# Sums of squares for the later norms: one matmul a block in place of four, the remaining adds on GpSimd, placed two output tiles later

## The chip, the cores and the metric

The kernel runs on the eight cores of one Trainium2 chip. Each core takes one sequence of the batch (2048 positions, 1024 channels) and computes the whole trunk on it; the cores exchange nothing. The metric is device time in microseconds of the slowest core.

## The reference

Two layers, each with two RMS norms, and a final norm. What matters here is the norm and where it stands:

```python
def rms_norm(x, g):
    y = x * lax.rsqrt(jnp.mean(x * x, axis=-1, keepdims=True) + EPS)
    return y * g

def hybrid_layer(x, ...):
    h = rms_norm(x, norm1)
    z = h @ w_in                       # 1024 -> 5120
    ...                                # SSM, convolution and pooling branches, gates
    x = x + merged @ w_out             # 1024 -> 1024
    h = rms_norm(x, norm2)
    x = x + (silu(h @ w_gate) * (h @ w_up)) @ w_down    # hidden 2816
    return x

# two layers, then rms_norm(x, final_norm)
```

So there are five norms: 0 (start of layer 0), 1 (between w_out and the feed-forward part of layer 0), 2 (start of layer 1), 3 (as 1, in layer 1) and 4 (the final one).

## The kernel before

Activations lie transposed: channels on the partitions, 512 positions along the free dimension. x is a float32 buffer of 4 blocks of positions by 8 tiles of 128 channels; a tile is 128x512.

The mean over channels is taken on TensorE: a constant 128x128 matrix holding 1/1024 (ONESB) is multiplied with tiles of squares, so that every partition of the result holds the sum. For one norm n and one block b the steps are:

- `square(n, b, kt)`: ScalarE squares tile kt of x into SQ[kt] (bfloat16). There is one SQ buffer of eight tiles for all blocks, so the first square of a block waits until the sum of the block before has been read (`prev_stat`).
- For a block that is `paired` (norms 1 to 4, but not the last block of norm 4), GpSimd adds the odd tile of squares onto the even one, in place, four adds a block (L859).
- `stat(n, b)`: TensorE sums the tiles of squares into one PSUM bank (through `chain`, L922): four matmuls for a paired block, eight otherwise. ScalarE then takes a logarithm (L1290) and an exponential (L1293), which gives the reciprocal root.
- `apply(n, b)`: VectorE multiplies the eight tiles of x by gain and root (L1452): into H, or in norm 4 into x itself, from which SP stores the block.

A hand-written list, `course()`, gives one order of steps; each engine walks through it and does its own part of each step, so that the list is the order of every engine's queue. Waits between engines are on semaphores. The steps that fill x are `w_out` (norms 1 and 3; blocks in the order 3, 0, 1, 2) and the last third of `down` (norms 2 and 4; blocks in the order 0 to 3). For each block they make eight output tiles `dp`, each a chain of eight matmuls on TensorE into one of eight PSUM banks, which are taken in turn, and an addition into x on VectorE (L1452 for w_out, L1449 for down). Squares of a block stand in the list next to its tiles; `stat` and `apply` of the block before stand behind tile `dp == 1`. In norms 1 and 3 the last block's `stat` stands among the first feed-forward products (`up`, two chains of eight matmuls each); in norm 2 it stands in the next layer, behind the four products `u` of block 0, which use banks 4 to 7 only, and whose results ScalarE copies out (L1301) and sends on by eight DMAs that it issues itself (L1310). In norm 4 it stands at the end of the program.

GpSimd's queue also issues the weight loads (L865), each behind the step that frees its slot; during the last block of `w_out` four such loads stand among its squares. SP's queue issues the spill of x to DRAM (between the layers) and the stores, behind `stat` and `apply` of the block.

Of the kernel before, what the change touches and what calls it, by code (L numbers as in the profile page):

```python
# [8 lines left out]
ALU = mybir.AluOpType  # L9
# [4 lines left out]
ORD = (3, 0, 1, 2)  # L14
NB = 4
KT = 8
# [43 lines left out]
def slot_no(l, kind, i, again=False):  # L60

    at = [n for n, (ll, _, k, j) in enumerate(LOADS) if (ll, k, j) == (l, kind, i)]
    return at[-1] if again else at[0]


def course():


    out = []

    def put(*what):
        out.append(what)

    def freed(n, *key):

        if n + NSLOT < len(LOADS):
            put("load", n + NSLOT, key)

    def step(g, n=1):
        for _ in range(n):  # L80
            for what in next(g, ()):
                put(*what)
# [120 lines left out]
    for l in range(NL):  # L203
# [171 lines left out]
        for k, b in enumerate(ORD):  # L375
            for dp in range(8):
                put("w_out", l, b, dp)
                if dp == 1 and k:
                    put("stat", 2 * l + 1, ORD[k - 1])
                    put("apply", 2 * l + 1, ORD[k - 1])  # L380
                if dp == 1:
                    put("square", 2 * l + 1, b, 0)
                if dp:
                    put("square", 2 * l + 1, b, dp)
                if k == 3 and dp % 2:
                    freed(slot_no(l, "wo", dp // 2), "w_out", l, b, dp)
        gen = iter(())
        for ci, (f0, nf) in enumerate(FCHUNKS):
            fi = 0
            if ci == 0:  # L390
                for f in range(2):
                    for b in ORD[:3]:
                        put("up", l, ci, f, b)
                        if f == 0 and b == ORD[0]:
                            put("stat", 2 * l + 1, ORD[3])
                            put("apply", 2 * l + 1, ORD[3])
                if l + 1 < NL:
                    gen = prep(l + 1, iter(()))
                for f in range(2):
                    put("up", l, ci, f, ORD[3])  # L400
                    freed(slot_no(l, "f", f0 + f), "upu", l, ci, f, ORD[3])
                fi = 2
            while fi < nf:
                for b in range(NB):
                    put("up", l, ci, fi, b)
                    step(gen)
                freed(slot_no(l, "f", f0 + fi), "upu", l, ci, fi, 3)
                fi += 1
            if ci < 2:
                for b in range(NB):  # L410
                    for dp in range(8):
                        put("down", l, ci, b, dp)
                for s in range(nf // 2):
                    freed(slot_no(l, "d", f0 // 2 + s), "down", l, ci, 3, 7)
        drain(gen)
        for b in range(NB):
            for dp in range(8):
                put("down", l, 2, b, dp)
                if dp == 1 and b:
                    put("stat", 2 * l + 2, b - 1)  # L420
                    put("apply", 2 * l + 2, b - 1)
                    put("spill" if l + 1 < NL else "store", b - 1)
                if dp == 1:
                    put("square", 2 * l + 2, b, 0)
                if dp:
                    put("square", 2 * l + 2, b, dp)
        for s in range(FCHUNKS[2][1] // 2):
            freed(slot_no(l, "d", FCHUNKS[2][0] // 2 + s), "down", l, 2, 3, 7)
# [31 lines left out]
def build_once(table):  # L460
# [33 lines left out]
    def at(name, shape, dt, off):  # L494
        return nc.alloc_sbuf_tensor_at(name, [128] + list(shape), dt, offset=off)

    COLS = at("cols_s", [NCOL], F32, o_const)
    ONESB = at("onesb", [128], BF16, o_const + 1472)
# [51 lines left out]
    SQ = at("sq", [8, 512], BF16, o_rb)  # L550
# [21 lines left out]
    ps = nc.alloc_psum_tensor("ps", [128, 8, 512], F32)  # L572

    order = course()
    P, A, V, G = (Tally(nc, name, 1, table) for name in ("pe_done", "act_done", "dve_done", "pool_done"))
    DS = {}

    def ds(name):

        if name not in DS:  # L580
            DS[name] = Tally(nc, "d_" + name, 16, table)
        return DS[name]
# [7 lines left out]
    def slot(n):  # L590
        return SLOT[n % NSLOT]
# [8 lines left out]
    def paired(n, b):  # L600

        return n > 0 and (n, b) != (4, 3)
# [234 lines left out]
    def gpsimd(e):  # L837
        def begin():
            e.dma_start(out=IDENT[:, :], in_=d_ident[:, :]).then_inc(ds("ident").sem, ds("ident").tick())
            e.memset(ZT[:, :], 0.0).then_inc(G.sem, G.tick("zt"))  # L840

        def x_first():
            for n in range(NSLOT):
                t = ds("slot%d" % n)
                if n % 2 == 0:
                    b = (0, 1, 3)[n // 2]
                    e.wait_ge(ds("x%d_3" % b).sem, ds("x%d_3" % b).at(0))
                e.dma_start(out=slot(n)[:, :], in_=d_w[LOADS[n][0], LOADS[n][1]]).then_inc(t.sem, t.tick(n))

        def k_zero():  # L850
            t = ds("k_zero")
            e.wait_ge(G.sem, G.at("zt"))
            for i in range(0, 8, 2):
                e.dma_start(out=s_k[:, i:i + 2].rearrange("p i j t -> p (i j) t"), in_=ZT[:, :]).then_inc(t.sem, t.tick())

        def square(n, b, kt):
            if paired(n, b) and kt % 2:
                e.wait_ge(A.sem, A.at("square", n, b, kt))
                e.tensor_tensor(out=SQ[:, kt - 1], in0=SQ[:, kt - 1], in1=SQ[:, kt], op=ALU.add  # L859
                                ).then_inc(G.sem, G.tick("pair", n, b))  # L860

        def load(n, key):
            t = ds("slot%d" % (n % NSLOT))
            e.wait_ge(P.sem, P.at(*key))
            e.dma_start(out=slot(n)[:, :], in_=d_w[LOADS[n][0], LOADS[n][1]]).then_inc(t.sem, t.tick(n))  # L865

        def pt_in(l):
            t = ds("ptaps")
            e.wait_ge(V.sem, V.at("apply", 2 * l, 3))
            if l:  # L870
                e.wait_ge(ds("spill3").sem, ds("spill3").at())
            e.dma_start(out=PT[:, :], in_=d_pt[:, :]).then_inc(t.sem, t.tick(l))

        def uc_pad(l):
            if l:
                e.wait_ge(P.sem, P.at("down", 0, 2, 3, 7))
            else:
                for i in range(2):
                    e.wait_ge(ds("tab%d" % i).sem, ds("tab%d" % i).at(l, i))
            e.memset(UC[:, :, :, 0:2], 0.0).then_inc(G.sem, G.tick("uc_pad", l))  # L880

        def hc_pad(l):
            if l:
                for kk in (5, 6, 7):
                    e.wait_ge(ds("turn_c%d" % (kk % 4)).sem, ds("turn_c%d" % (kk % 4)).at(kk))
                    e.wait_ge(ds("turn_s%d" % (kk % 4)).sem, ds("turn_s%d" % (kk % 4)).at(kk))
            else:
                e.wait_ge(A.sem, A.at("k1", 0, 1))
                e.wait_ge(V.sem, V.at("k0", 0, 1))
            e.memset(HC[:, :, :, 0:4], 0.0).then_inc(G.sem, G.tick("hc_pad", l))  # L890

        parts = dict(begin=begin, k_zero=k_zero, x_first=x_first, square=square, load=load, pt_in=pt_in, uc_pad=uc_pad, hc_pad=hc_pad)
        for what, *at in order:
            if what in parts:
                parts[what](*at)
# [3 lines left out]
    def tensor(e):  # L899
        ring = dict(of=tuple(range(8)), turn=0, at=[0] * 8, tile=[None] * 8)  # L900

        def take(i, key):

            had, ring["tile"][i], where[key] = ring["tile"][i], key, i
            ring["turn"] += 1
            ring["at"][i] = ring["turn"]
            return had

        def oldest():
            return min(ring["of"], key=lambda i: ring["at"][i])  # L910

        def read_out(had):

            t = A if had in A.known else V
            return t.sem, t.at(*had)
# [4 lines left out]
        def chain(out, pairs):  # L920
            for k, (a, b) in enumerate(pairs):
                ins = e.matmul(out, lhsT=a, rhs=b, start=k == 0, stop=k == len(pairs) - 1)  # L922
            return ins

        def stat(n, b):
            i = oldest()
            had = take(i, ("stat", n, b))
            if had:
                e.wait_ge(*read_out(had))
            if n == 0 and b == 0:  # L930
                e.wait_ge(V.sem, V.at("ones"))
            e.wait_ge(A.sem, A.at("square", n, b, 7))
            if paired(n, b):
                e.wait_ge(G.sem, G.at("pair", n, b))
            chain(ps[:, i], [(ONESB[:, :], SQ[:, kt]) for kt in range(0, KT, 2 if paired(n, b) else 1)]).then_inc(P.sem, P.tick("stat", n, b))

        def proj(key, n, m, b, h_of=None, slot_new=False):
            i = oldest()
# [962 lines left out]
```

## Time and profile before

| what | us |
|---|---|
| two timed runs | 2049.54 and 2387.17 |
| their median | 2218.35 |
| the profiled execution | 2046.0 |
| its span, first to last instruction, slowest core | 2044.1 |
| spans of the eight cores | 2034.1 to 2044.1 |
| TensorE busy (share of the span) | 1949.7 (95%) |
| VectorE | 997.5 (49%) |
| ScalarE | 629.8 (31%) |
| GpSimd | 156.1 (8%) |

Times within the profile are of its slowest core, counted from the span's start. Busy shares are averages over stages; matmuls of one chain overlap in the pipeline, so the time that a chain takes is read from the starts of the next instructions, not from the sum of durations. In a timeline row the first number is the start, the second the time to the end of the merged group, and the bracket at its end the idle time of that engine before it and what ended it.

### The profile page before, as it was taken

What the parts mean: (1) busy time and instruction counts of PE and PEld (TensorE: products, weight loads), DVE (VectorE), ACT (ScalarE), POOL (GpSimd) and SP (SyncE); (2) the same over time, 40 slices, a digit from 0 to 9 for tenths busy, and PEclk for the clock granted to TensorE, in tenths of its full rate; (3) what the DMA queues carried; (4) which work ended last, traced back from release to release, by engine and by line L of the source; (5) the groups of instructions that cost most, each with busy time, mean ns of one, the idle gap of its engine ahead of it and who ended that gap; (6) DMA issues with size and microseconds to landing.
All of it is one profiled execution on the core that took longest, in us unless ns stands there. A gap on an engine that the chain in (4) does not pass through costs nothing.

```text
span 2044.1 us, 29196 instructions; the slowest of 8 cores (2034.1 to 2044.1 us)
## 1 busy us (share of the span) xinstructions
PE 1949.7 (95%) x10484; PEld 885.4 (43%) x10484; DVE 997.5 (49%) x1437; ACT 629.8 (31%) x1040; POOL 156.1 (8%) x226
## 2 busy tenths in 40 slices
PE   4798999999999999999999999999999999999996
PEld 1344444444444444444444444444444444444442
DVE  6789564444554445431453886444446223133236
ACT  6423672222333102221232258222224110101123
POOL 1001000000220000000220000000012000000011
PEclk9899999999999999999999999999999999999998
DMA  9558541212432124232266684212242220312203
GB/s 231 139 95 145 122 103 30 42 25 38 144 61 43 31 42 74 63 73 42 83 203 121 139 163 88 61 21 42 42 145 42 42 42 6 67 32 52 32 10 165
DMA packets 80107, 160.52 MB, mean 79 GB/s; under 512 B 17632, under 2 KB 50784, under 8 KB 77152
## 3 DMA queue, kind: packets, MB, share of 16 engines
q0 software_dynamic: 22352, 80.19, 22.9%
q1 hardware_dynamic: 55056, 77.41, 12.6%
q8 instruction: 88, 1.44, 0.3%
q10 hardware_dynamic: 2560, 1.05, 0.3%
q14 instruction: 51, 0.42, 0.1%
HBM read 195.68 MB, written 27.39 MB: 109 GB/s over the span
## 4 chain that ended last, share of the span: by engine, by line
PE 84%; DVE 7%; ACT 3%; issue 3%; ACTq 1%; POOL 1%; DMA 1%; DVEq 0%; SPq 0%; POOLq 0%
PE ps L922 80%; DVE tmp L1449 2%; DVE h L1452 2%; PE ps L1081 2%; ACTq L1310 1%; POOL sq L859 1%; ACT sq L1281 1%; DVE tmp L1673 1%; PE ps L1061 1%; DVE x L1452 1%; DVE hprev L1449 0%; DVE gt L1449 0%; DMA slot<-wts 0%; PE ps L1028 0%; ACT rs L1290 0%
## 5 line engine op out<-in xcount | busy, mean ns | idle before, releaser
L922 PE MATMUL ps<-h,slot 128*128 128x512 bf16 x5376 | 1205.3, 381 | 14.9 <-DVE h L1452 6.6
L922 PEld LDWEIGHTS ps<-h,slot 128*128 128x128 bf16 x5376 | 526.5, 98 | 654.9 <-issue 30.8
L1449 DVE TENSOR_TENSOR actb<-ps,sgf 128x512 bf16<-128x512 f32 x176 | 121.5, 691 | 416.1 <-PE ps L922 396.3
L922 PE MATMUL ps<-actb,slot 128*128 128x512 bf16 x1408 | 305.9, 379 | 0.0
L1431 ACT ACTIVATE sgf<-ps 128x512 f32<-128x512 f32 x176 | 105.0, 597 | 629.0 <-PE ps L922 622.5
L1452 DVE SCALAR_TENSOR_TENSOR acc<-gt,ps 128x512 f32<-128x512 f32 x180 | 123.4, 687 | 238.2 <-PE ps L922 235.4
L1424 ACT ACTIVATE gt<-ps,hb 128x512 f32<-128x512 f32 x192 | 131.1, 687 | 333.1 <-PE ps L922 333.1
L922 PEld LDWEIGHTS ps<-actb,slot 128*128 128x128 bf16 x1408 | 137.8, 98 | 166.1
L865 POOL DMA_DIRECT2D slot<-wts x144 | 76.4, 533 | 1561.3 <-PE ps L922 1392.8
L1449 DVE TENSOR_TENSOR x<-ps,x 128x512 f32<-128x512 f32 x192 | 129.8, 688 | 130.4 <-PE ps L922 130.4
L1281 ACT ACTIVATE sq<-x 128x512 bf16<-128x512 f32 x160 | 94.1, 624 | 122.9 <-DVE x L1452 64.1
L1452 DVE SCALAR_TENSOR_TENSOR h<-x,cols_s,rs 128x512 bf16<-128x512 f32 x128 | 94.3, 806 | 64.3 <-ACT rs L1293 64.3
L922 PE MATMUL ps<-mg,slot 128*128 128x512 bf16 x512 | 113.5, 383 | 5.1 <-DVE mg L1452 5.1
L922 PE MATMUL ps<-g,slot 128*128 128x512 bf16 x384 | 94.0, 379 | 0.0
L859 POOL TENSOR_TENSOR sq<-sq 128x512 bf16<-128x512 bf16 x60 | 71.4, 1190 | 190.3 <-ACT sq L1281 189.5
L922 PEld LDWEIGHTS ps<-mg,slot 128*128 128x128 bf16 x512 | 50.4, 99 | 67.2 <-issue 8.3
L922 PE MATMUL ps<-yb,slot 128*128 128x512 bf16 x256 | 65.7, 379 | 1.0 <-DVE acce L1452 1.0
L922 PE MATMUL ps<-po,wpr 128*128 128x512 bf16 x256 | 65.7, 379 | 0.0
L922 PE MATMUL ps<-sq,onesb 128*128 128x512 bf16 x100 | 28.2, 418 | 37.8 <-ACT sq L1281 31.2
L1081 PE MATMUL ps<-hc,slot 128*32 128x512 bf16 x1152 | 63.7, 379 | 0.0
L922 PEld LDWEIGHTS ps<-g,slot 128*128 128x128 bf16 x384 | 37.3, 98 | 46.0 <-issue 1.7
L1452 DVE SCALAR_TENSOR_TENSOR x<-ps,x 128x512 f32<-128x512 f32 x64 | 41.2, 681 | 29.0 <-PE ps L922 29.0
(138 smaller groups left out, 1035.8 us busy)
## 6 DMA issues: line engine op xcount, KB each, us to landing
slot<-wts POOLq DMA_DIRECT2D x150, 512.0 KB, 6.4
x<-xT SPq DMA_DIRECT2D x16, 512.0 KB, 17.7
x<-xT SPq DMA_DIRECT2D x4, 2048.0 KB, 17.7
x_mid<-x SPq DMA_DIRECT2D x4, 2048.0 KB, 6.9
x<-x_mid SPq DMA_DIRECT2D x4, 2048.0 KB, 16.9
outT<-x SPq DMA_DIRECT2D x4, 2048.0 KB, 6.4
uc<-stg SPq DMA_DIRECT2D x64, 64.0 KB, 6.3
hc<-stg SPq DMA_DIRECT2D x32, 128.0 KB, 3.1
```

The lines of the kernel that those rows point to most:

```text
L859: e.tensor_tensor(out=SQ[:, kt - 1], in0=SQ[:, kt - 1], in1=SQ[:, kt], op=ALU.add).then_inc(G.sem, G.tick("pair", n, b))
L865: e.dma_start(out=slot(n)[:, :], in_=d_w[LOADS[n][0], LOADS[n][1]]).then_inc(t.sem, t.tick(n))
L922: ins = e.matmul(out, lhsT=a, rhs=b, start=k == 0, stop=k == len(pairs) - 1)
L1061: t = e.matmul(halves(ps[32 * gg:32 * gg + 32, k + b]), lhsT=PT[:, POOL_TILES.index(pool_tile(m, b, a))], rhs=taps(UC, 2, 4 * m + gg, a), ...
L1081: t = e.matmul(halves(ps[32 * gg:32 * gg + 32, i]), lhsT=w[:, (n % 64) * 32:(n % 64) * 32 + 32], rhs=taps(HC, 4, 4 * gg + m, a), start=a = ...
L1281: e.activation(out=SQ[:, kt], in_=X[:, b, kt], func=AF.Square).then_inc(A.sem, A.tick("square", n, b, kt))
L1310: e.dma_start(out=to, in_=of).then_inc(t.sem, t.tick())
L1424: e.activation(out=GT[i % 8][:, :], in_=ps[:, bank("gate", l, j, b, k)], func=AF.Tanh, bias=HB[:, l, k * 8 + j:k * 8 + j + 1], scale=0.5). ...
L1431: e.activation(out=SGF[len(sg) % 2][:, :], in_=ps[:, bank("upg", l, ci, fi, b)], func=AF.Silu).then_inc(A.sem, A.tick("upg", l, ci, fi, b))
L1449: return e.tensor_tensor(out=out, in0=a, in1=b, op=op)
L1452: return e.scalar_tensor_tensor(out=out, in0=a, scalar=s, in1=b, op0=op0, op1=op1)
L1673: e.tensor_tensor_scan(out=TMP[:, 2 * i + 1, q4], data0=rb, data1=TMP[:, 2 * i, q4], initial=0.0, op0=ALU.mult, op1=ALU.add).then_inc(V.se ...
```

## The change

For a paired block GpSimd now adds the eight tiles of squares to one: after each odd tile the pair as before, after tiles 3 and 7 the two pairs of four, and after tile 7 the two fours. That is seven adds a block in place of four. Each of the later adds waits for GpSimd's own adds before it. `stat` then does one matmul for a paired block. In the list, `stat` and `apply` of the block before, the spill or store that goes with them, and the first squares of a block stand behind tile `dp == 3` instead of `dp == 1`; the squares of tiles 0 to 3 follow there together. In norms 1 and 3 the last block's `stat` stands behind the second `up` step instead of the first. Norm 2's last `stat` and norm 4's last stay where they are.

```diff
         for k, b in enumerate(ORD):
             for dp in range(8):
                 put("w_out", l, b, dp)
-                if dp == 1 and k:
+                if dp == 3 and k:
                     put("stat", 2 * l + 1, ORD[k - 1])
                     put("apply", 2 * l + 1, ORD[k - 1])
-                if dp == 1:
-                    put("square", 2 * l + 1, b, 0)
-                if dp:
+                if dp == 3:
+                    for kt in range(3):
+                        put("square", 2 * l + 1, b, kt)
+                if dp > 2:
                     put("square", 2 * l + 1, b, dp)
...
                         put("up", l, ci, f, b)
-                        if f == 0 and b == ORD[0]:
+                        if f == 0 and b == ORD[1]:
                             put("stat", 2 * l + 1, ORD[3])
                             put("apply", 2 * l + 1, ORD[3])
...
                 put("down", l, 2, b, dp)
-                if dp == 1 and b:
+                if dp == 3 and b:
                     put("stat", 2 * l + 2, b - 1)
                     put("apply", 2 * l + 2, b - 1)
                     put("spill" if l + 1 < NL else "store", b - 1)
-                if dp == 1:
-                    put("square", 2 * l + 2, b, 0)
-                if dp:
+                if dp == 3:
+                    for kt in range(3):
+                        put("square", 2 * l + 2, b, kt)
+                if dp > 2:
                     put("square", 2 * l + 2, b, dp)
...
         def square(n, b, kt):
-            if paired(n, b) and kt % 2:
-                e.wait_ge(A.sem, A.at("square", n, b, kt))
-                e.tensor_tensor(out=SQ[:, kt - 1], in0=SQ[:, kt - 1], in1=SQ[:, kt], op=ALU.add
-                                ).then_inc(G.sem, G.tick("pair", n, b))
+            if not paired(n, b) or kt % 2 == 0:
+                return
+            e.wait_ge(A.sem, A.at("square", n, b, kt))
+            e.tensor_tensor(out=SQ[:, kt - 1], in0=SQ[:, kt - 1], in1=SQ[:, kt], op=ALU.add).then_inc(G.sem, G.tick())
+            for w in (2, 4):
+                if (kt + 1) % (2 * w) == 0:
+                    lo = kt + 1 - 2 * w
+                    e.wait_ge(G.sem, G.n)
+                    e.tensor_tensor(out=SQ[:, lo], in0=SQ[:, lo], in1=SQ[:, lo + w], op=ALU.add
+                                    ).then_inc(G.sem, G.tick("pair", n, b))
...
-            chain(ps[:, i], [(ONESB[:, :], SQ[:, kt]) for kt in range(0, KT, 2 if paired(n, b) else 1)]).then_inc(P.sem, P.tick("stat", n, b))
+            chain(ps[:, i], [(ONESB[:, :], SQ[:, kt]) for kt in range(0, KT, KT if paired(n, b) else 1)]).then_inc(P.sem, P.tick("stat", n, b))
```

## Rows read from the trace of the kernel before

**Rows 1.** The page, busy time of each engine, share of the span, instructions.
```profile
PE 1949.7 (95%) x10484; PEld 885.4 (43%) x10484; DVE 997.5 (49%) x1437; ACT 629.8 (31%) x1040; POOL 156.1 (8%) x226
```

**Rows 2.** GpSimd's adds, line 859: duration ns min/median/max, first and last start.
```profile
L859 POOL TENSOR_TENSOR sq<-sq x60: 1147/1155/1356, 528.2 to 2014.1; 128x512 bf16<-128x512 bf16 x60
```

**Rows 3.** TensorE's waits: us in total, times, longest us.
```profile
PE ps L922 <- POOL sq L859: 6.5, 6, 1.2
```

**Rows 4.** Timeline of norm 4, from the first sum to the third.
```profile
1984.67 1.03 PE L922 MATMUL ps<-sq,onesb 128*128 128x512 bf16 x4
...
1985.83 1.28 ACT L1290 ACT_TABLE_LOAD   x1 [2.93 <-PE ps L922]
...
2000.68 1.02 PE L922 MATMUL ps<-sq,onesb 128*128 128x512 bf16 x4 [1.17 <-POOL sq L859]
...
2001.54 13.98 PE L922 MATMUL ps<-actb,slot 128*128 128x512 bf16 x64
2001.85 0.69 ACT L1290 ACTIVATE rs<-ps,epsc 128x512 f32<-128x512 f32 x1 [2.62 <-PE ps L922]
...
2003.17 1.13 ACT L1281 ACTIVATE sq<-x 128x512 bf16<-128x512 f32 x2
2003.37 6.29 DVE L1452 SCALAR_TENSOR_TENSOR x<-x,cols_s,rs 128x512 f32<-128x512 f32 x8 [3.06 <-ACT rs L1293]
2004.44 1.35 POOL L859 TENSOR_TENSOR sq<-sq 128x512 bf16<-128x512 bf16 x1 [3.91 <-ACT sq L1281]
2009.58 3.67 DVE L1449 TENSOR_TENSOR x<-ps,x 128x512 f32<-128x512 f32 x6
2010.35 3.62 ACT L1281 ACTIVATE sq<-x 128x512 bf16<-128x512 f32 x6 [6.04 <-DVE x L1449]
2011.71 3.55 POOL L859 TENSOR_TENSOR sq<-sq 128x512 bf16<-128x512 bf16 x3 [5.92 <-ACT sq L1281]
...
2015.41 1.02 PE L922 MATMUL ps<-sq,onesb 128*128 128x512 bf16 x4
```

**Rows 5.** Applies, line 1452, min/median/max ns: block with one add beside, then without.
```profile
L1452 DVE SCALAR_TENSOR_TENSOR x<-x,cols_s,rs x8: 739/740/1642, 2003.4 to 2008.9; 128x512 f32<-128x512 f32 x8
L1452 DVE SCALAR_TENSOR_TENSOR x<-x,cols_s,rs x8: 743/744/750, 2018.1 to 2022.7; 128x512 f32<-128x512 f32 x8
```

**Rows 6.** Timeline of the last, unpaired block: applies ahead of it, and its sum.
```profile
2018.09 5.39 DVE L1452 SCALAR_TENSOR_TENSOR x<-x,cols_s,rs 128x512 f32<-128x512 f32 x8 [1.78 <-ACT rs L1293]
...
2028.46 1.89 PE L922 MATMUL ps<-sq,onesb 128*128 128x512 bf16 x8 [1.67 <-ACT sq L1281]
```

**Rows 7.** Timeline from norm 2's third sum into layer 1.
```profile
1035.87 1.02 PE L922 MATMUL ps<-sq,onesb 128*128 128x512 bf16 x4
...
1054.93 5.68 ACTq L1310 DMA_DIRECT2D ud<-stg  x8
...
1060.78 0.69 ACT L1290 ACTIVATE rs<-ps,epsc 128x512 f32<-128x512 f32 x1 [5.93 <-PE ps L922]
...
1061.61 8.79 PE L922 MATMUL ps<-h,slot 128*128 128x512 bf16 x40 [1.41 <-ACT rs L1290]
```

**Rows 8.** Timeline of norm 1, its third and last sum, and GpSimd between them.
```profile
571.16 1.02 PE L922 MATMUL ps<-sq,onesb 128*128 128x512 bf16 x4
...
583.33 0.57 POOL L865 DMA_DIRECT2D slot<-wts  x1
583.92 1.17 POOL L859 TENSOR_TENSOR sq<-sq 128x512 bf16<-128x512 bf16 x1
...
586.92 1.02 PE L922 MATMUL ps<-sq,onesb 128*128 128x512 bf16 x4 [0.92 <-POOL sq L859]
```

**Rows 9.** Timeline of TensorE behind three of its waits.
```profile
56.93 5.30 PE L922 MATMUL ps<-h,slot 128*128 128x512 bf16 x16 [3.30 <-DVE h L1452]
...
521.25 19.11 PE L922 MATMUL ps<-mg,slot 128*128 128x512 bf16 x80 [2.53 <-DVE mg L1452]
...
1505.64 17.43 PE L922 MATMUL ps<-mg,slot 128*128 128x512 bf16 x80 [2.54 <-DVE mg L1452]
```

**Rows 10.** Windows: us, then PE, PEld, DVE, ACT, POOL busy, PEclk, DMA share, GB/s.
```profile
56.90:60.30 3.40, 3.37 (x9) 1.26 (x10) 1.97 (x3) 2.09 (x5) 0.00 (x0) 0.54 0.82 268
```

## The prediction

> **What bounds the kernel now.** I read the busy shares first: TensorE works for 95% of the span [rows 1], so removed matmuls look like time saved. Then GpSimd's groups and TensorE's waits: GpSimd does only 60 adds of squares, most of 1.155 us [rows 2], some 70 us, yet TensorE waits six times, 6.5 us in all, for an add to end [rows 3]. So the summing matmul sits at the edge of a second chain. I took the timeline around it [rows 4] to see which of two paths ends last between one block's sum and the next.
>
> Call S the start of a summing group. TensorE's path: four summing matmuls take 2001.54 − 2000.68 = 0.86 us, 0.216 each; with 64 of the projection, 68 × 0.216 = 14.7 us. The other path is a loop. S is followed by ScalarE's logarithm at +1.17, the exponential, then VectorE's eight applies from 2003.37 (+2.69). They stand in VectorE's queue ahead of the next tiles' additions into x, the first of which starts 6.21 us after the first apply (2009.58). From it 0.77 to a square (2010.35), 1.36 more to a GpSimd add (2011.71), 3.55 for three adds: 2015.26, +14.58. The next sum starts at 2015.41, 14.73 after S. The two paths are equal to 0.1 us. In the first interval of a norm (1984.67 to 2000.68) the loop has a table load of 1.28 more; it takes 16.01, and TensorE waits 1.17. This decides the case: matmuls taken from TensorE give time only if the loop gets shorter too.
>
> **What the change removes.** Fifteen blocks are paired (four in norms 1 to 3, three in norm 4); each sums once instead of four times: 15 × 3 × 0.216 = 9.7 us of TensorE. In an interval TensorE's path becomes 65 × 0.216 = 14.0 us. The placing two tiles later moves where the sum stands; the interval still holds eight tiles. It helps only a norm's first sum, which follows a block without applies.
>
> **What it does to the loop.** (a) One matmul, not four, ahead of the logarithm: −0.65; the applies start at +2.04.
>
> (b) Four x tiles are ready when the sum releases the squares' buffer, so ScalarE squares four tiles in a row, about 0.57 us apart (2003.17, two in 1.13), from +1.84, and GpSimd makes three adds, two pairs and a four, from about +3.1. All fall into the applies; before, one did. What that costs is seen in the durations: with one add beside them, seven of eight applies take 0.74 us and one 1.642; with none all take 0.743 to 0.750 [rows 5]. The eight take 6.21 to the next start with the add, and 5.39 busy without [rows 4, 6]. The add itself grows to 1.35. The additions into x, which read PSUM, keep 0.61 each beside adds [rows 4]. So an add costs the applies 0.90 us. Waiting adds and applies should alternate, as the one add got in between two applies; I take 2 × 0.90 = 1.80 more. Bounds: nothing, if the applies keep adds out or they fall behind; 2 × 1.35, if each holds VectorE for its whole length.
>
> The Trainium skill (SBUF — State Buffer, section on the shared port pair) says that a VectorE instruction with two SBUF inputs and a GpSimd instruction that reads SBUF exclude each other for the whole instruction. The doubled apply agrees. Taken to the letter, each added add costs 1.155 instead of 0.90: 0.5 us more an interval, 5.6 over eleven.
>
> (c) So the first addition after the applies starts at 2.04 + 6.21 + 1.80 = +10.05. Four tiles wait for it now, not six, but the last squares again come 0.6 us apart, and the first pair can start 0.77 + 1.36 later, at +12.18.
>
> (d) Behind it stood three adds; now stand pair, pair, four and eight: 3.55 + 1.18 = 4.73. The four and the eight each wait for GpSimd's own previous result. No such wait is in the trace; I take 0.1 each, the order of the 0.15 us from last add to sum in rows 4, with bounds 0 and 0.2. Ready at +17.1, next sum at +17.25. Queued behind these waits on GpSimd are only weight loads, used many tiles later.
>
> TensorE would come at +14.0, so it waits 3.2 us, and 4.5 in each first interval, where the table load stays. Intervals become 18.53 and 17.25, from 16.01 and 14.73: **+2.52 us each**. Three quarters of the loss is the applies' 1.8; the extra adds (1.38) are half paid by the 0.65.
>
> **Norms 1 and 3** have a third interval, over two products of the feed-forward part: 571.16 to 586.92, 15.76 us with two weight loads between the adds [rows 8]. In the new order one load (0.57, with its gap 0.59) stands between the last pairs: 17.25 + 0.59 = 17.84, +2.1. With the last sum's −0.65: 2 × 2.52 + 2.1 − 0.65 = +6.5 each. (Norm 1's second interval is 0.2 longer before; I leave that out.) The two-tiles-later placing cancels inside, 16 matmuls more ahead of the first sum, 16 fewer behind the last.
>
> **Norm 2** ends in layer 1's first product. Its first sum comes 16 matmuls later, +3.45, and two intervals add 5.04: +8.5 at S of block 2. Before, 32 matmuls with two more tiles ahead hid the last chain. Now the second of these four products needs the PSUM bank of down tile 4 (these products have banks 4 to 7 alone), which VectorE empties only at +10.8; they end at +16.0. ScalarE copies the last by +16.75, issues eight DMAs for 5.68, and only then takes the logarithm [rows 7], ready at about +23.4. The fourth product of the next block needs that bank: +23.5 against 1061.61 − 1035.87 = 25.74. Net 8.5 − 2.24 = **+6.3**. The late sum (+17.25) hides behind the DMAs. SP's spills (and in norm 4 the stores of all but the last block) are placed with the sums and move with them, but nobody waits for them within tens of us.
>
> **Norm 4**: +3.45, 2 × 2.52, then the unpaired last block. Without adds the applies end at 2.04 + 5.39, the additions start at +7.35, the last of four at +9.18; square 0.77 later, 0.63 long, 0.15 to the sum: +10.73 against 2028.46 − 2015.41 = 13.05 [rows 4, 6], −2.32. Net **+6.2**. The final eight-matmul sum and the store are untouched.
>
> **The clock.** After a 3.30 us wait TensorE ran 16 matmuls in 5.30 us, and its granted clock was 0.54 in 56.9 to 60.3: mostly the lower level of 1.2 GHz [rows 9, 10]. After 2.53 and 2.54 us it fell once (80 matmuls in 19.11) and once not (17.43): 1.7 us a fall. Waits of 3.2 to 4.5 us should bring falls, but inside a norm the lost time comes out of the next wait. Only after the last sums of norms 1 and 3 (wait 3.8) is TensorE the bound: 2 × 1.7 = +3.4.
>
> **Sum.** 2 × 6.5 + 6.3 + 6.2 + 3.4 = 28.9. The profiled execution took 2046.0 us around a span of 2044.1; the two timed runs gave 2049.5 and 2387.2, so their median 2218.35 lies by neither, and I forecast an execution like the profiled one: 2046.0 + 28.9 = **2075 us, 1.4% slower**.
>
> **Rivals.**
> 1. *The applies pay little.* Applies keep the early adds out or these slip behind them; then 1.80 and the clock go: eleven intervals × 1.8 + 3.4 = 23 less, 2052 us. Against it: the add beside the applies got its turn in the middle, at the cost of a whole apply. For it: GpSimd has idle time up to +12. Chance 0.2.
> 2. *Faster.* The loop is no bound: adds beside applies and the longer tail are covered, and the matmuls come off. −9.7, also the 6.5 us of waits, and +6 at the end and the handover, where VectorE's applies come two tiles later: about 2037. Against it: rows 4 show the loop at TensorE's length already. Chance 0.06.
> 3. *Slower by over 2%.* Each early add holds VectorE for its whole 1.35 us, three per interval: 0.45 × 3 × 11 = 15 more, 2090. It decides where the eight applies pass 9.2 us (8.1 and another 1.1; eleven times that makes 2%). For it: alternation makes each add wait too. Chance 0.08.
> Forecast as it stands, within about 7 us: 0.66.
>
> **Range.** To rival 1's end below (2052), less 2 for free self-waits: 2050; above, 0.2 for each self-wait (+2) and part of rival 3: 2085. About 0.18 is left out. A measurement of this kernel tells about 2% (41 us) from no change: faster by that 0.01, within 0.91, slower 0.08.
>
> **What the new profile would show.** TensorE's wait for GpSimd's add at 30 to 40 us instead of 6.5; sums 18.5 and 17.3 us apart; 105 adds; three doubled applies in a set, the eight near 8.1 us; one table load per first interval as before; a granted clock below 1 behind the longest waits. Adds clustered behind the applies would mean rival 1; sums 14 us apart rival 2. My reckoning is most open in how three adds and eight applies interleave, and in the self-waits.

## The result and the profile after

The change makes the kernel slower: the ratio of the times is 1.0197, 95% interval 1.0167 to 1.0227, against 2046.9 us before, so about 2087 us. Run again beside other kernels it came to 1.0175 (1.0136 to 1.0215). The forecast was 2075 with a range of 2050 to 2085: the right sign, 12 us short, and the time is 2 us outside the range. Runs in which a whole die shows a lower clock are left out of these ratios; the profiled run of the changed kernel is one of them, so its rows below are those of core 5, on the die that was not touched (2073.4 us against 2043.2 of the same core before). Among the runs that count there are some in which two or four cores end about 20 us behind the rest; the text calls them late cores, and they set the time, since the metric is the slowest core. The runs without late cores take 2077.6 to 2084.8 us, mean 2080.2, which lies inside the range.

The page of core 5 after: busy time of each engine. TensorE has 45 matmuls fewer and is busy as long as before [rows 1], but over a longer span:

```profile
span 2073.4 us, 29196 instructions; the slowest of 8 cores (2067.5 to 2246.2 us)
...
PE 1949.4 (94%) x10439; PEld 882.6 (43%) x10439; DVE 1017.4 (49%) x1437; ACT 627.4 (30%) x1040; POOL 215.3 (10%) x271
```

The adds by line, L862 the pairs and L867 the fours and eights (answers [rows 2]), then the waits of TensorE (answers [rows 3]):

```profile
L862 POOL TENSOR_TENSOR sq<-sq x60: 1142/1156/1603, 526.2 to 2041.5; 128x512 bf16<-128x512 bf16 x60
L867 POOL TENSOR_TENSOR sq<-sq x45: 1147/1152/1418, 530.9 to 2044.1; 128x512 bf16<-128x512 bf16 x45
```
```profile
PE ps L930 <- POOL sq L867: 31.5, 11, 4.4
```

The 6.5 us of waiting for adds have become 31.5, in eleven waits: one for each interval that the prediction counted. The timeline of norm 4 on core 5, first sum to third (answers [rows 4]):

```profile
2009.36 0.38 PE L930 MATMUL ps<-sq,onesb 128*128 128x512 bf16 x1
...
2027.90 0.58 PE L930 MATMUL ps<-sq,onesb 128*128 128x512 bf16 x1 [4.35 <-POOL sq L867]
...
2028.64 0.69 ACT L1298 ACTIVATE rs<-ps,epsc 128x512 f32<-128x512 f32 x1 [4.76 <-PE ps L930]
...
2029.96 2.17 ACT L1289 ACTIVATE sq<-x 128x512 bf16<-128x512 f32 x4
...
2030.15 8.08 DVE L1460 SCALAR_TENSOR_TENSOR x<-x,cols_s,rs 128x512 f32<-128x512 f32 x8 [4.60 <-ACT rs L1301]
...
2031.23 2.90 POOL L862 TENSOR_TENSOR sq<-sq 128x512 bf16<-128x512 bf16 x2 [3.47 <-ACT sq L1289]
2034.28 1.42 POOL L867 TENSOR_TENSOR sq<-sq 128x512 bf16<-128x512 bf16 x1
2038.16 3.67 DVE L1457 TENSOR_TENSOR x<-ps,x 128x512 f32<-128x512 f32 x6
...
2040.30 2.35 POOL L862 TENSOR_TENSOR sq<-sq 128x512 bf16<-128x512 bf16 x2 [4.60 <-ACT sq L1289]
...
2042.79 2.44 POOL L867 TENSOR_TENSOR sq<-sq 128x512 bf16<-128x512 bf16 x2
...
2045.38 0.38 PE L930 MATMUL ps<-sq,onesb 128*128 128x512 bf16 x1 [1.76 <-POOL sq L867]
```

The intervals are 18.54 and 17.48 us (forecast 18.53 and 17.25). Eight applies take 8.08 us with three adds inside them, and all else waits behind: additions into x, squares, four adds, sum. Applies of one block (answers [rows 5]), three of the eight doubled:

```profile
L1460 DVE SCALAR_TENSOR_TENSOR x<-x,cols_s,rs x8: 737/749/1644, 2012.7 to 2020.0; 128x512 f32<-128x512 f32 x8
```

The last block (answers [rows 6]), and the windows behind two of the waits (answers [rows 10]):

```profile
2047.42 5.39 DVE L1460 SCALAR_TENSOR_TENSOR x<-x,cols_s,rs 128x512 f32<-128x512 f32 x8 [3.00 <-ACT rs L1301]
...
2056.07 3.57 PE L930 MATMUL ps<-sq,onesb 128*128 128x512 bf16 x8 [3.36 <-ACT sq L1289]
```
```profile
2027.90:2031.30 3.40, 3.40 (x9) 1.31 (x10) 1.15 (x2) 2.57 (x5) 0.07 (x1) 0.54 0.01 2
2056.00:2059.40 3.40, 3.33 (x8) 1.02 (x8) 0.00 (x0) 0.00 (x0) 0.00 (x0) 0.50 0.73 308
```

The last sum comes 10.69 us behind the third, as forecast (10.73), but its eight matmuls take 3.57 us instead of 1.89 [rows 6]: after a wait of 3.36 us TensorE runs at the lower level of 1.2 GHz, granted clock 0.50, and nothing hides that at the end of the program. Core 5 shows the fall at its full size. On the other three cores of this die the same sum takes 2.52 to 2.65 us behind waits of 3.35 to 3.41; core 4:

```profile
2053.96 2.52 PE L930 MATMUL ps<-sq,onesb 128*128 128x512 bf16 x8 [3.40 <-ACT sq L1289]
```

The step into layer 1 (answers [rows 7]):

```profile
1049.25 0.38 PE L930 MATMUL ps<-sq,onesb 128*128 128x512 bf16 x1 [0.35 <-POOL sq L867]
...
1060.12 5.34 PE L930 MATMUL ps<-h,slot 128*128 128x512 bf16 x24 [1.86 <-DVE x L1457]
...
1066.24 5.55 ACTq L1318 DMA_DIRECT2D ud<-stg  x8
...
1066.52 0.38 PE L930 MATMUL ps<-sq,onesb 128*128 128x512 bf16 x1 [1.05 <-POOL sq L867]
...
1072.79 7.50 PE L930 MATMUL ps<-h,slot 128*128 128x512 bf16 x34 [0.70 <-ACT rs L1298]
```

The wait for the bank ends at +10.87 (forecast +10.8), the fourth product starts at +23.54 (+23.5). In norm 1 the third interval is 595.64 − 577.85 = 17.79 (forecast 17.84; answers [rows 8]):

```profile
577.85 0.38 PE L930 MATMUL ps<-sq,onesb 128*128 128x512 bf16 x1 [1.97 <-POOL sq L867]
...
595.64 0.38 PE L930 MATMUL ps<-sq,onesb 128*128 128x512 bf16 x1 [3.61 <-POOL sq L867]
```

### The profile page after: what moved, and what is told of

The parts are those of the page before. It is cut to its first block, busy times and chain, and to the rows that moved or that the text cites. A ratio compares the mean times of both kernels' runs of the same rounds, so it can differ in the third digit from the quotient of the medians.

```text
span 2246.2 us, 29196 instructions; the slowest of 8 cores (2067.5 to 2246.2 us)
## 1 busy us (share of the span) xinstructions
PE 2154.5 (96%) x10439; PEld 931.0 (41%) x10439; DVE 1019.5 (45%) x1437; ACT 628.3 (28%) x1040; POOL 215.7 (10%) x271
## 3 DMA queue, kind: packets, MB, share of 16 engines
q0 software_dynamic: 22352, 80.19, 21.1%
## 4 chain that ended last, share of the span: by engine, by line
PE 86%; DVE 6%; ACT 3%; issue 2%; POOL 2%; DMA 1%; SPq 1%; ACTq 0%; DVEq 0%; POOLq 0%
PE ps L930 81%; PE ps L1089 2%; DVE h L1460 2%; DVE x L1460 1%; ACT sq L1289 1%; DVE tmp L1457 1%; PE ps L1069 1%; POOL sq L862 1%; POOL sq L867 1%; SPq L704 0%; DVE tmp L1681 0%; ACT rs L1298 0%; ACTq L1318 0%; PE ps L1104 0%; DMA slot<-wts 0%
## 5 line engine op out<-in xcount | busy, mean ns | idle before, releaser
L930 PE MATMUL ps<-h,slot 128*128 128x512 bf16 x5376 | 1339.4, 411 | 7.5 <-DVE h L1460 4.9
L930 PEld LDWEIGHTS ps<-h,slot 128*128 128x128 bf16 x5376 | 557.5, 104 | 747.8 <-issue 454.2
L930 PE MATMUL ps<-actb,slot 128*128 128x512 bf16 x1408 | 341.3, 410 | 0.0
L930 PEld LDWEIGHTS ps<-actb,slot 128*128 128x128 bf16 x1408 | 145.9, 104 | 192.7 <-issue 111.3
L1460 DVE SCALAR_TENSOR_TENSOR h<-x,cols_s,rs 128x512 bf16<-128x512 f32 x128 | 110.4, 933 | 66.3 <-ACT rs L1301 66.3
L930 PE MATMUL ps<-mg,slot 128*128 128x512 bf16 x512 | 126.6, 414 | 5.1 <-DVE mg L1460 5.1
L930 PE MATMUL ps<-g,slot 128*128 128x512 bf16 x384 | 103.3, 408 | 0.0
L862 POOL TENSOR_TENSOR sq<-sq 128x512 bf16<-128x512 bf16 x60 | 75.8, 1271 | 174.2 <-ACT sq L1289 173.9
L930 PE MATMUL ps<-yb,slot 128*128 128x512 bf16 x256 | 72.0, 408 | 0.5 <-DVE acce L1460 0.5
L1089 PE MATMUL ps<-hc,slot 128*32 128x512 bf16 x1152 | 70.4, 408 | 0.0
L930 PE MATMUL ps<-sq,onesb 128*128 128x512 bf16 x55 | 20.6, 494 | 50.5 <-ACT sq L1289 32.3
## 6 DMA issues: line engine op xcount, KB each, us to landing
x<-xT SPq DMA_DIRECT2D x16, 512.0 KB, 17.7
x<-x_mid SPq DMA_DIRECT2D x4, 2048.0 KB, 17.5
```

What stands on the lines that cost most here:

```text
L1089: t = e.matmul(halves(ps[32 * gg:32 * gg + 32, i]), lhsT=w[:, (n % 64) * 32:(n % 64) * 32 + 32], rhs=taps(HC, 4, 4 * gg + m, a), start=a = ...
L1460: return e.scalar_tensor_tensor(out=out, in0=a, scalar=s, in1=b, op0=op0, op1=op1)
```

## The experiments

Theory L is the prediction's: the loop from one sum over root, applies, tiles and adds to the next sets the interval, and early adds hold the applies. Ratios are to the kernel before on the same chip. Of each edit the main lines are shown; `...` marks a cut.

**Placing alone.** Only the order changes; adds and four summing matmuls stay as before.
```diff
-                if dp == 1 and k:
+                if dp == 3 and k:
                     put("stat", 2 * l + 1, ORD[k - 1])
...
             if paired(n, b) and kt % 2:
                 e.wait_ge(A.sem, A.at("square", n, b, kt))
                 e.tensor_tensor(out=SQ[:, kt - 1], ...).then_inc(G.sem, G.tick("pair", n, b))
```


> Order of the changed kernel (sums and first squares behind tile 3), but the adds and the four summing matmuls of the kernel before. Theory L (the loop from one sum over root, applies, tiles and adds to the next sets the interval, and early adds hold the applies 0.90 us each): applies start at +2.69, two early adds instead of one make the first addition +9.80, two adds behind it, next sum ready at +14.45, under TensorE's 14.7; intervals 15.7 and 14.7, third one of norms 1 and 3 15.05; time within 3 us of the kernel before. Rival P (the placing itself costs, since the squares come late and in a burst): intervals of 17 or more, most of the 35 us of the change.

Ratio 1.0006 (0.9997 to 1.0016). Norm 4's first interval, 15.72 from 1977.97, and its second, on core 4:
```profile
1993.69 1.02 PE L924 MATMUL ps<-sq,onesb 128*128 128x512 bf16 x4 [0.88 <-POOL sq L861]
...
2008.36 1.03 PE L924 MATMUL ps<-sq,onesb 128*128 128x512 bf16 x4
```
The second is 14.67 with no wait; the third interval of norms 1 and 3 is 14.97. The placing neither costs nor gives in the sum; rival P falls. It does bring one thing: the wait ahead of the last sum is 3.41 us on every core, where the kernel before has 1.67 [rows 6], and the eight matmuls behind it take 1.89 us on three cores and 2.56 to 3.08 on the other five.

**Adds alone.** Seven adds and one summing matmul, in the order of the kernel before.
```diff
-                if dp == 3 and k:
+                if dp == 1 and k:
                     put("stat", 2 * l + 1, ORD[k - 1])
```


> Seven adds and one summing matmul, but the order of the kernel before (sums behind tile 1). Theory L: one early add beside the applies as before, but six adds stand behind the first addition: first pair at +10.38, six times 1.18 and three waits, sum at about +17.9; intervals 19.2 and 17.9 and a wait of 2 us at each norm's first sum; 5 to 12 us slower than the changed kernel. Rival P (the placing costs): faster than the changed kernel, near the kernel before.

Ratio 1.0232 (1.0208 to 1.0257), slower than the whole change. The runs without late cores take 2093.3 to 2096.1 us, 14 more than those of the changed kernel (2080.2), a little above the 5 to 12 expected. In two of its seven runs cores 4 and 5 are late; the profiled run is one. On core 4 the granted clock is down to 0.81 behind norm 1's last sum:
```profile
640.00:700.00 60.00, 60.00 (x237) 25.15 (x235) 24.02 (x55) 12.36 (x23) 2.11 (x4) 0.81 0.21 33
```
First interval of norm 4 on core 4 19.07 (from 2042.78), the second:
```profile
2061.85 0.59 PE L928 MATMUL ps<-sq,onesb 128*128 128x512 bf16 x1 [4.88 <-POOL sq L865]
...
2079.86 0.38 PE L928 MATMUL ps<-sq,onesb 128*128 128x512 bf16 x1 [2.21 <-POOL sq L865]
```
18.01, against 17.9 forecast (17.8 to 19.1 over all cores and norms). So the later place even helps the added adds: three of them run beside the applies instead of behind them.

**Root in PSUM.** The changed kernel, but applies read the root from its PSUM bank, all blocks but a norm's last.
```diff
-            rs = RS[b % 2][:, :]
+            rs = ps[:, bank("stat", n, b)] if rs_in_ps(n, b) else RS[b % 2][:, :]
...
-            if prev_rs(n, b):
+            if prev_rs(n, b) and not rs_in_ps(n, b):
...
-                stt(X[:, b, kt] if n == 4 else H[:, b, kt], X[:, b, kt], col(gain + kt), RS[b % 2][:, :], ALU.mult,
+                stt(X[:, b, kt] if n == 4 else H[:, b, kt], X[:, b, kt], col(gain + kt),
+                    ps[:, bank("stat", n, b)] if rs_in_ps(n, b) else RS[b % 2][:, :], ALU.mult,
```


> The changed kernel, but for all blocks but the last of a norm the reciprocal root stays in its PSUM bank, so that the applies have one SBUF input and one PSUM input. Theory L: adds no longer hold the applies; every apply about 0.65 to 0.75 us, eight in 5.0 to 5.4 instead of 8.08; adds 1.15 instead of 1.4; intervals 15.8 and 14.5 instead of 18.5 and 17.5; 30 to 38 us faster than the changed kernel, within 5 us of the kernel before. Rival A (the seven adds and their waits on each other are the cost, not what they do to the applies): intervals stay over 17, time as the changed kernel.

Ratio 1.0005 (0.9989 to 1.0021). The adds run beside the applies as in the changed kernel, and neither holds the other:
```profile
1981.95 5.36 DVE L1465 SCALAR_TENSOR_TENSOR x<-x,cols_s,ps 128x512 f32<-128x512 f32 x8 [2.23 <-ACT ps L1306]
1983.04 2.27 POOL L865 TENSOR_TENSOR sq<-sq 128x512 bf16<-128x512 bf16 x2 [5.62 <-ACT sq L1294]
1985.45 1.16 POOL L870 TENSOR_TENSOR sq<-sq 128x512 bf16<-128x512 bf16 x1
1987.22 3.67 DVE L1462 TENSOR_TENSOR x<-ps,x 128x512 f32<-128x512 f32 x6
...
1994.45 0.38 PE L935 MATMUL ps<-sq,onesb 128*128 128x512 bf16 x1 [1.50 <-POOL sq L870]
```
```profile
L1465 DVE SCALAR_TENSOR_TENSOR x<-x,cols_s,ps x8: 742/742/747, 1981.9 to 1986.6; 128x512 f32<-128x512 f32 x8
```
The single apply is as long as before (742 ns); what is gone is the doubling. Two adds take 2.27 us instead of 2.90. Intervals 15.69 and 14.42 in norm 4. With all seven adds in place, the whole loss of the change is gone: rival A falls. The added adds by themselves just eat up the matmuls that they save. The wait ahead of the last sum stays (3.53 us on core 5), and with it the fall behind it (3.24 to 3.57 us for eight matmuls on all cores).

**Adds behind the applies.** The same collision, taken away in time.
```diff
+            if kt == 1 and prev_stat(n, b)[0] == n:
+                e.wait_ge(V.sem, V.at("apply", *prev_stat(n, b)))
             e.wait_ge(A.sem, A.at("square", n, b, kt))
```


> The changed kernel, but GpSimd's first add of a block waits for the end of the applies of the block before (within a norm), so that no add runs beside applies. Theory L: applies 5.39 instead of 8.08, the first addition at +7.35 instead of +10.05; now GpSimd's queue ends last: three adds from +7.5, four with their waits behind them (4.9), sum at +16.25; intervals 17.5 and 16.25 instead of 18.55 and 17.3 to 17.5; 10 to 16 us less on a core, 2060 to 2068 us. Rival A (the adds' own chain is the cost, what they do to the applies is none): adds that start later make intervals longer than 18.5 and 17.5.

Ratio 1.0091 (1.0077 to 1.0106), 2066.2 us; cores 2049 to 2064.
```profile
2003.23 5.39 DVE L1462 SCALAR_TENSOR_TENSOR x<-x,cols_s,rs 128x512 f32<-128x512 f32 x8 [2.36 <-ACT rs L1303]
...
2008.83 2.27 POOL L864 TENSOR_TENSOR sq<-sq 128x512 bf16<-128x512 bf16 x2 [10.25 <-DVE x L1462]
...
2014.77 2.44 POOL L869 TENSOR_TENSOR sq<-sq 128x512 bf16<-128x512 bf16 x2
2017.35 0.58 PE L932 MATMUL ps<-sq,onesb 128*128 128x512 bf16 x1 [3.25 <-POOL sq L869]
```
Intervals 17.44 and, on another core, 16.17, as theory L has them: a later start of the adds makes the interval a microsecond shorter, and rival A falls again.

**Spread applies.** The changed kernel, one apply behind each output tile instead of eight in a row (in norm 4 the stores move one block later with them).
```diff
-                if dp == 3 and k:
+                if dp != 3:
+                    apply_some(1)
+                elif k:
+                    apply_some()
                     put("stat", 2 * l + 1, ORD[k - 1])
-                    put("apply", 2 * l + 1, ORD[k - 1])
+                    apply_later(2 * l + 1, ORD[k - 1])
...
+    def apply_later(n, b):
+        late.extend(("apply", n, b, (kt,)) for kt in range(KT))
```


> The changed kernel, but the eight applies of a block stand one behind each output tile in the order, not all in a row. Theory L: the tiles no longer wait for the applies, the last square comes 1.6 us behind TensorE's last tile and four adds and two waits later the sum is ready, under TensorE's path; intervals 14.0 with no wait, even with the applies held by adds; matmuls saved (9.7) and the old waits (6.5) come off: 2028 to 2034 us, 0.7% faster than the kernel before. Rival A (adds and their waits on each other are the cost): intervals of 16 or more and no gain on the kernel before.

Ratio 0.9959 (0.9945 to 0.9974), 2037.9 us: faster than both kernels, but 4 us short of the expectation. Second and third sum of norm 4:
```profile
1997.37 0.38 PE L951 MATMUL ps<-sq,onesb 128*128 128x512 bf16 x1 [0.89 <-POOL sq L888]
2011.39 0.38 PE L951 MATMUL ps<-sq,onesb 128*128 128x512 bf16 x1
```
14.02 with no wait, as expected, in spite of adds and applies that still hold each other; but the first interval is 15.08: the table load had been forgotten in the expectation.

**Spread applies in the kernel before.** The same edit on four matmuls and the old place.
```diff
-                if dp == 1 and k:
+                if dp != 1:
+                    apply_some(KT if dp == 0 else 1)
+                elif k:
                     put("stat", 2 * l + 1, ORD[k - 1])
-                    put("apply", 2 * l + 1, ORD[k - 1])
+                    apply_later(2 * l + 1, ORD[k - 1])
```


> The kernel before (four summing matmuls, sums behind tile 1), but with the eight applies one behind each output tile instead of in a row. Theory L: the loop no longer sets the interval; TensorE's path does, 14.7 us in each interval: 2 to 4 us less a norm, 2036 to 2041 us, and the kernel with spread applies and one summing matmul is then another 3 to 9 us faster, as fewer matmuls pay only where TensorE is the bound. Rival A (the chain of adds is what counts): with three adds fewer this is as fast as or faster than the one with seven adds.

Ratio 0.9956 (0.9944 to 0.9969), 2039.7 us; intervals 14.67 to 14.68, no wait for adds. The time is as expected, the second half is a miss: with one summing matmul the spread kernel was not measurably faster (0.9959). That is the sign of rival A, but not its reason: in both spread kernels the intervals behind the first run without a wait for adds. What ate the saving is the table load above and the step into layer 1 below.

**Spread applies and an early table load.**
```diff
+            if n and kt == 0 and b == ((0, 1, 2, 3) if n % 2 == 0 else ORD)[0]:
+                e.activation(out=EPSC[:, 2:3], in_=EPSC[:, 0:1], func=AF.Ln).then_inc(A.sem, A.tick())
             if kt == 0:
                 had = prev_stat(n, b)
```


> The changed kernel with spread applies, and a logarithm of one column on ScalarE ahead of a norm's first square, so that the table is loaded before the first sum. Theory L: the first interval of each norm falls from 15.08 to 14.03, four times 1.05: about 4 us faster than with spread applies alone, 2033 to 2036 us. Rival: the table load is hidden already, or comes back elsewhere: no difference.

Ratio 0.9941 (0.9929 to 0.9954), 2035.3 us, the best version here. All intervals are at TensorE's length:
```profile
1985.37 0.38 PE L951 MATMUL ps<-sq,onesb 128*128 128x512 bf16 x1
1999.40 0.38 PE L951 MATMUL ps<-sq,onesb 128*128 128x512 bf16 x1
```
Against the spread kernel with four matmuls it is 4.4 us faster by the medians, of 9.7 saved. Most of the other half goes at the step into layer 1: from norm 2's first sum to norm 3's the kernel with one matmul takes 516.2 us against 515.5 (means of eight cores), although 2.6 us of matmuls are gone there. Another 0.9 us each goes behind the last sums of norms 1 and 3. Why was not tested.

**The change once more.** The same code, beside the next one.

> The changed kernel itself, once more, beside the next three on the same chip. Both theories: intervals 18.55 and 17.3 to 17.7, an undisturbed core 2066 to 2079 us, time 2079 to 2097. Open is why its time lies 6 to 22 us over the 2075 of the forecast, while its intervals are those forecast.

Ratio 1.0175 (1.0136 to 1.0215): 2077.6 to 2079.2 us in the runs without late cores, 2099.3 in the profiled one, in which cores 2 and 3 are late (the number of such runs in the expectations below, 7 of 20, was a miscount: six of the 20 runs of this kernel have them). On core 2 the granted clock is 0.81 from 600 to 760 us, behind norm 1's last sum, and 629 matmuls go into that stretch; on core 0 751 do, at 1.00:
```profile
600.00:760.00 160.00, 160.00 (x629) 67.25 (x628) 56.54 (x109) 27.01 (x45) 4.22 (x8) 0.81 0.16 30
```

**Waits filled.** The changed kernel, with TensorE kept at work on constants while it waits for a sum.
```diff
+            if n and b != seq[0] and (n, b) != (2, 3):
+                for _ in range(56 if b == seq[1] else 36):
+                    e.matmul(ps[:, i, 0:128], lhsT=ONESB[:, :], rhs=ONESB[:, :], start=True, stop=True)
             e.wait_ge(A.sem, A.at("square", n, b, 7))
```


> The changed kernel with idle TensorE time filled: where a sum waits for adds (second to last sum of a norm, not that of layer 1's start), 56 (first interval) or 36 matmuls of 128 columns on constants run ahead of the wait, into the bank that the sum then overwrites. They take 2 to 3 us of waits of 3.2 to 4.4. Theory K (the falls of TensorE's clock behind these waits are the mis-sized term): intervals 18.5 and 17.26 every time, the last sum's eight matmuls in 1.9 us instead of 3.6, no fall behind the last sums of norms 1 and 3; 5 to 9 us less on each core, and the runs in which two or four cores end 20 us late go away: 2070 to 2076 us. Rival N (waits and clock have nothing to do with it): within 2 us of the changed kernel.

Ratio 1.0129 (1.0110 to 1.0147), 2072.9 to 2075.1 us. The intervals are 18.55 and 17.27 (17.5 in norm 1). Window and row of the last sum, core 4:
```profile
2054.90:2058.30 3.40, 1.89 (x8) 0.71 (x8) 0.00 (x0) 1.20 (x2) 0.00 (x0) 1.00 0.73 308
```
```profile
2054.97 1.89 PE L930 MATMUL ps<-sq,onesb 128*128 128x512 bf16 x8 [1.41 <-ACT sq L1293]
```
Extra work on TensorE, the engine that is busy 94% of the span, makes the kernel faster: by 4.8 us against the runs of the changed kernel beside it that have no late cores (2078.6 to 2073.8). Once more:

> The kernel with matmuls on constants in TensorE's waits once more, for the number of its runs. Theory K (long waits bring the falls of the clock, and the runs in which two or four cores end 20 us late): cores at 2061 to 2073 us, no run with two or four cores 20 us behind the rest (changed kernel: 7 of 20 runs); time 2072 to 2076. Rival N (those runs come by themselves): they appear here too, about one run in three.

Ratio 1.0131 (1.0112 to 1.0150), and again no late cores; the mean of the six runs of both is 2073.9, that of the eight runs of the changed kernel without late cores 2080.2, over two series that were not all run side by side.

**Idle time alone.** Is it the waits that make cores late? The kernel before, with three adds more that nobody reads behind the last pair.
```diff
+                for j in range(3 if kt == 7 else 0):
+                    e.wait_ge(G.sem, G.n)
+                    e.tensor_tensor(out=SQ[:, 1], in0=SQ[:, 3], in1=SQ[:, 5], op=ALU.add
+                                    ).then_inc(G.sem, G.tick("pair", n, b))
```


> The kernel before with three adds more on GpSimd behind a block's last pair, one after the other, whose result nobody reads; the sum waits for the last. Everything else is as before; only TensorE's waits grow: 3.4 us at a norm's first sum, intervals 19.8 and 18.6 (waits of 5.1 and 3.8). That alone is 52 us: 2098 and the clock. Theory K (long waits of TensorE bring the falls of the clock and the runs in which two or four cores end 20 us late): falls behind the waits, time 2100 to 2115 in some runs, and cores 20 us late in about a third of the runs, as in the changed kernel, without any of its code. Rival N (those runs belong to the changed kernel's code or come by themselves): no such runs, as in the kernel before.

Ratio 1.0338 (1.0320 to 1.0356), 2115 to 2119 us, with falls behind the waits. They lengthen intervals too: 19.89 us become up to 21.1, 18.6 up to 21.2. Norm 1 on core 2, second and third sum:
```profile
564.76 1.87 PE L926 MATMUL ps<-sq,onesb 128*128 128x512 bf16 x4 [5.05 <-POOL sq L863]
...
585.89 1.02 PE L926 MATMUL ps<-sq,onesb 128*128 128x512 bf16 x4 [3.38 <-POOL sq L863]
```
That interval is 21.13, and 18.83 with the waits filled. But no run in seven has two or four cores late; and one run of the kernel before in this series had four cores late by 35 us (2082.7). That half of theory K is not borne out. With the waits filled (56 matmuls in the first interval, 36 at the other sums):

> The same, with matmuls of 128 columns on constants in TensorE's waits (56 in the first interval, 36 at the other sums, none at layer 1's start). Same intervals, waits 2 to 3 us shorter. Theory K: few falls of the clock, 5 to 12 us less than without them, and no late cores. Rival N: the same time and the same share of late cores as without.

Ratio 1.0269 (1.0254 to 1.0284), 2103.1 to 2104.1 us. About 14 us less, a bit more than expected: what the falls that the filling prevents cost in this kernel, the longer intervals among it. Some falls stay (a second interval of 19.92 on core 5).

## Why the prediction was wrong

*What bounds it, the loop.* Right. TensorE's path and the loop were equal before; in the new kernel the loop ends last in all eleven intervals.

*(a) to (d).* Right to some 0.2 us: applies 8.08 (8.1), last addition and adds as laid out, intervals 18.54 and 17.3 to 17.7 (18.53 and 17.25; the longest are norm 1's, whose 0.2 the prediction had left out), 17.79 (17.84), 17.27 at the handover (17.25). The 0.90 us an early add, taken three times, was shown by taking the collision away in two ways, the root in PSUM and the adds behind the applies. The Trainium skill (SBUF — State Buffer, sections "SBUF: two separate sides" and "Who interferes with whom") says that of a VectorE instruction with two SBUF inputs and a GpSimd instruction that reads SBUF the one that starts first holds the shared ports for its whole length and the other is blocked, and that a VectorE instruction with at most one SBUF input, outside its 2-port modes, does not contend. The trace agrees as to who collides: 8.08 us for eight applies with two SBUF inputs, 5.36 with one. The letter of it, 1.155 us an add, is more than the measured 0.90, and the measurement decides.

*The self-waits.* The four adds behind the first addition take 4.93 us (2040.30 to 2045.23), the 4.73 and twice 0.1 of the prediction.

*Norm 2 and norm 4.* Right, to the bank wait and the DMAs, apart from the clock and the last sum of norm 4.

*The clock.* This is the step that failed. It charged falls at two places only, behind the last sums of norms 1 and 3, 2 × 1.7 = 3.4 us, and norm 4 called the final eight-matmul sum untouched. The two falls came as priced: from norm 1's last sum to norm 2's first ten undisturbed cores of the changed kernel (in its two profiled executions) take 1.7 us more than the cores with filled waits (0 to 2.9), from norm 3's to norm 4's 1.9. The last sum of all was missed, although its wait follows from the prediction's own numbers: 10.73 less 33 matmuls of 0.216 is 3.6 us, and it was 3.35 to 3.41. The eight matmuls behind it take 2.4 to 3.57 us instead of 1.89 on these cores, and that lies on the path. That inside a norm the lost time comes out of the next wait is nearly true here: where the sum itself runs at the lower level, the second interval is 17.48 instead of 17.26. In all, filled waits give 4.8 us side by side and 6.3 over both series, where the term was 3.4.

The rest of the sum is borne out by the kernel with filled waits. From each norm's first sum to the next norm's it takes 6.5, 6.2 and 6.5 us more than the kernel before (forecast without the clock 6.5, 6.3, 6.5), and 2.8 more from norm 4's first sum to the end (6.2 less the 3.45 of the placing). Without its clock term the forecast was 2071.6; this kernel measured 2073.9.

*The range.* It came from what the loop could cost and held nothing for the clock. Of the 12 us by which the forecast is short, the clock term accounts for 1.4 to 2.9. The larger part, the 7 us from 2080 to 2087, is the runs with late cores, for which the prediction has no term: some 160 us at a granted clock of 0.81 on a pair of cores cost 20 to 25 us, and the slowest core is the metric. They appeared in six of 20 runs of the changed kernel and in two of seven with the adds alone, in none of eight with filled waits, but also in none of seven with more idle time, and in the kernel before once. These are too few runs to tell the kernels apart, and what brings the late cores stays open.

*The rivals.* Rival 1 (applies pay little) did not come: three of eight applies double. One of its forms, adds behind the applies, took 2066 us when it was built and not 2052, since GpSimd's queue then ends last. Rival 2 is out while the applies stand in a row. Rival 3 would have needed 9.2 us of applies; there were 8.08.

## What to carry to other kernels

Before work is taken off the busiest engine, compare its path between two fixed points with the chain through the other engines between the same points; if they are equal, the saving is worth nothing until the chain is shorter, and here breaking up a row of eight applies was worth more than three matmuls in four. Adds moved to GpSimd are not free when VectorE reads two SBUF operands beside them: count each as most of its own length on VectorE (0.90 of 1.155 us here), or give VectorE one operand in PSUM. And where a change puts a wait ahead of TensorE work that ends the program or a stage, price a fall of the clock there: behind waits of 3.4 to 3.8 us it cost 0 to 2.9 us here.

## What the runs showed of the hardware

- Adds and applies hold each other in turn, never for a whole row: with three adds beside them eight applies take 8.08 us instead of 5.39, three times the 0.90 by which one grows (0.74 to 1.64 us), and the adds grow to 1.4 to 1.6.
- The same wait does not always bring a fall of the clock: with the placing alone a wait of 3.41 us on all eight cores was followed by eight matmuls in 1.89 us on three of them and in 2.56 to 3.08 on five.
- Matmuls on constants in a wait can keep the granted clock at 1.00 behind it (1.00 instead of 0.50 at the last sum): 4.8 to 6.3 us on the changed kernel, 14 us on the one with idle time added, there in part by shorter intervals.
- Two cores at a time went to a granted clock of 0.81 for some 160 us, at 599 us on both, and back to 1.00; in the run with the adds alone cores 4 and 5 did so for some 130 us.
